# Mask and unit-matrix matmuls without a reader ahead of TensorE's waits in a two-block transformer kernel

### What is the reference?

```python
h = layer_norm(x, ln0_g, ln0_b)
proj = h @ w_in + b_in
y_na = neighbourhood_attention(qa, ka, va, na_rpb) @ w_branch_na
y_swa = windowed_gqa_with_sink(qb, kb, vb, swa_sink) @ w_branch_swa
mixed = sigmoid(ga) * y_na + sigmoid(gb) * y_swa
h = layer_norm(ALPHA * h + mixed @ w_out + b_out, ln1_g, ln1_b)
u = square(relu(h @ w_ff1 + b_ff1))
x = layer_norm(ALPHA * h + u @ w_ff2 + b_ff2, ln2_g, ln2_b)
for layer in range(2):
    h = rms_norm(x, mix_pre_g[layer])
    m = pool_mixer(h, pool_w[0], pool_scale[0]) if layer == 0 \
        else swa_sink_attention(rope(h @ w_q), kk, vv, sinks) @ w_o
    x = x + rms_norm(m, mix_post_g[layer])
    f = conv_glu_ffn(rms_norm(x, ffn_pre_g[layer]), ...)
    x = x + rms_norm(f, ffn_post_g[layer])
```

### What was edited?

A helper `keep_busy` issues the mask matmul of the second attention a given number of times into a PSUM bank that nobody reads before it is started anew. It is called in seven places with 6 to 32 repeats; at the start TensorE multiplies the unit matrix by itself 32 times.

```diff
+            def keep_busy(bank, count):
+
+                for _ in range(count):
+                    m(bank[:, 0:P + T], ident_bf[:, :], mask2_bf[:, :], start=True, stop=True, skip_group_check=True)
+
...
                 pe.wait_ge(x_new, 4 * b + 1)
                 turn_half(res, 0, 0, False)
+                if k_post == MIXPOST0:
+                    keep_busy(aux, 7)
                 if k_post != MIXPOST1:
                     pe.wait_ge(post_gained, {MIXPOST0: 4, FFNPOST0: 8}[k_post])
                 pe.wait_ge(x_new, 4 * b + 2)
                 turn_half(res, 0, 1, False)
+                if k_post == MIXPOST1:
+                    keep_busy(wo_bank[0][0], 8)
                 pe.wait_ge(x_new, 4 * b + 3)
...
             pe.wait_ge(const_ready, 1)
+            for _ in range(32):
+                m(aux[:, 0:P], ident[:, :], ident[:, :], start=True, stop=True, skip_group_check=True)
...
                 attend1(2 * p)
 
+            keep_busy(down[2], 11)
             for q in range(1, 4):
                 for o in range(4):
                     branch_tile(q, o)
...
             for t in range(TT):
+                if t:
+                    keep_busy(wout_bank[0][0], 11)
                 for q in range(2):
                     pe.wait_ge(ln1_ready, 2 * t + q + 1)
                     turn_half(s_tok, t, q, t == 1)
...
             last_sums(U_FF + 2 * PAIRS1 - 2, [(j % 3, j + 1) for j in (PAIRS1 - 2, PAIRS1 - 1)])
+            keep_busy(aux, 32)
             pe.wait_ge(band_landed, 16)
...
             ins.then_inc(unit_done, 1)
+            keep_busy(aux, 24)
             turn_new(MIXPOST0)
...
                     out_chunk(u, DC - 1, (t,))
+            keep_busy(down[2], 6)
             turn_new(MIXPOST1)
```

### What does the profiler show before the change?

The page is one execution under the profiler, slowest core; times in us unless marked ns, Lnnn a source line. Parts: engine busy times, 40 slices in busy tenths (PEclk is TensorE's granted clock), DMA queues, the critical chain, the costliest instruction groups (busy, mean ns, idle before and its releaser), DMA issues.

```text
span 910.1 us, 15494 instructions
## 1 busy us (share of the span) xinstructions
PE 848.9 (93%) x6073; PEld 787.8 (87%) x6073; DVE 622.7 (68%) x815; ACT 468.8 (52%) x679; POOL 141.0 (15%) x132
## 2 busy tenths in 40 slices
PE   4998998998999999977999999999988699999997
PEld 4997887998899999967999999979777699999996
DVE  6866665669755555677777677778762777767776
ACT  5544667235444444454555455574664555545552
POOL 2261111006100000021111212000121011121110
PEclk9999999999999999988999999999999999999999
DMA  7962233562665555524355545445240345554541
GB/s 285 307 227 94 94 130 105 184 231 98 226 256 184 184 184 187 202 83 171 138 199 187 200 173 188 165 167 185 94 139 1 143 141 185 183 214 158 185 178 47
DMA packets 23064, 152.55 MB, mean 168 GB/s; under 512 B 2443, under 2 KB 3683, under 8 KB 5475
## 3 DMA queue, kind: packets, MB, share of 16 engines
q1 hardware_dynamic: 21648, 145.44, 45.0%
q10 hardware_dynamic: 1363, 6.37, 1.9%
HBM read 150.71 MB, written 1.09 MB: 167 GB/s over the span
## 4 chain that ended last, share of the span: by engine, by line
PE 67%; DVE 7%; ACT 2%; issue 1%; POOL 0%; DVEq 0%; POOLq 0%; ACTq 0%
PE up L976 13%; PE up L978 13%; PE up L977 13%; PE down L982 6%; PE down L983 6%; PE down L984 6%; DVE w_lo L1503 2%; PE up L1012 1%; PE down L1047 1%; PE down L1045 1%; PE down L1182 1%; PE down L1424 1%; PE down L1051 1%; PE up L1448 1%; DVE mid L1769 1%
## 5 line engine op out<-in xcount | busy, mean ns | idle before, releaser
L976 PE MATMUL up<-x_lo,w_hi 128*128 128x256 f32 x1248 | 356.1, 285 | 1.8 <-DVE w_lo L1503 1.8
L1503 DVE TENSOR_TENSOR w_lo<-w,w_hi 128x2048 fp32r<-128x2048 f32 x131 | 304.1, 2326 | 78.2 <-ACT w_hi L631 78.1
L977 PE MATMUL up<-x_hi,w_hi 128*128 128x256 f32 x1248 | 353.3, 283 | 0.0
L978 PE MATMUL up<-x_hi,w_lo 128*128 128x256 f32 x1248 | 353.3, 283 | 0.0
L631 ACT ACTIVATE w_hi<-w 128x2048 fp32r<-128x2048 f32 x132 | 251.5, 1907 | 71.4 <-PE down L984 27.4
L976 PEld LDWEIGHTS up<-x_lo,w_hi 128*128 128x128 f32 x1248 | 239.7, 192 | 4.2 <-DVE w_lo L1503 2.6
L977 PEld LDWEIGHTS up<-x_hi,w_hi 128*128 128x128 f32 x1248 | 239.7, 192 | 1.2
L978 PEld LDWEIGHTS up<-x_hi,w_lo 128*128 128x128 f32 x1248 | 239.5, 192 | 0.0
L982 PE MATMUL down<-w_hi,mid 128*128 128x512 f32 x256 | 100.1, 391 | 0.7 <-DVE w_lo L1503 0.7
L983 PE MATMUL down<-w_hi,mid 128*128 128x512 f32 x256 | 100.0, 391 | 0.0
L984 PE MATMUL down<-w_lo,mid 128*128 128x512 f32 x256 | 99.6, 389 | 0.0
(11 more groups left out here) (243 smaller groups left out, 1062.4 us busy)
## 6 DMA issues: line engine op xcount, KB each, us to landing
w<-w_stream SPq DMA_DIRECT2D x134, 1024.0 KB, 4.7
gates<-vec_store ACTq DMA_DIRECT2D x5, 1024.0 KB, 5.6
region<-rpb SPq DMA_DIRECT2D x2, 768.0 KB, 12.1
gates<-x_in SPq DMA_DIRECT2D x2, 512.0 KB, 4.3
result<-res SPq DMA_DIRECT2D x4, 256.0 KB, 2.0
con<-consts SPq DMA_DIRECT2D x1, 801.0 KB, 6.4
proj<-bands ACTq DMA_DIRECT2D x1, 544.0 KB, 3.9
gates<-vec_store ACTq DMA_DIRECT2D x1, 512.0 KB, 3.6
```

Of the source, the lines that this page charges most:

```text
L976: m(out_ap, w_hi[slot][:, w_cols:w_cols + P], xl, start=first, stop=False, skip_group_check=True)
L977: m(out_ap, w_hi[slot][:, w_cols:w_cols + P], xh, start=False, stop=False, skip_group_check=True)
L978: return m(out_ap, w_lo[slot][:, w_cols:w_cols + P], xh, start=False, stop=last, skip_group_check=True)
L1503: v.tensor_tensor(lo_of(n), w32[s][:, :], hi_of(n).bitcast(F32), ALU.subtract).then_inc(w_lo_ready, 1)
```

### What were the times without the change?

| | |
|---|---|
| time before, median of 3 runs | 914.12 us (911.68 to 914.93) |
| time of the profiled execution | 911.93 us |
| its span | 910.1 us |
| mean granted TensorE clock | 0.985 |
| PE busy | 848.9 us (93%), 6073 matmuls |
| DVE (VectorE) busy | 622.7 us (68%) |
| ACT (ScalarE) busy | 468.8 us (52%) |
| POOL (GpSimd) busy | 141.0 us (15%) |
| chain that ended last | PE 67%, DVE 7%, ACT 2% |

### Faster or slower?

The edit hardly moved the run time (-0.45%).

The changed kernel takes 908.8 us (median of 5 runs, 906.9 to 909.17), the kernel before 914.12 us. The ratio is 0.9955, with a 95% interval from 0.9939 to 0.9971: 4.1 us less of 914.12 us (2.7 to 5.6 us). The two medians alone differ by 5.3 us; the text goes by the ratio.

A forecast was written before the change was run, and what follows sets the result against it. The prediction took TensorE, busy for 93% of the span, to bound the kernel. Its stage gains summed to 4.15 us of 914.1 us, giving 910.0 us, with a range from 906.5 to 913.5 us.

The forecast's parts named there:

- branch products: At the branch, three matmuls take 0.65 us instead of 0.36 us for five chunks, nobody else is waited for: 1.5 us gained.
- bands: Pooling bands: first half ends 1.6 us earlier, but the second waits for VectorE's scaling, so 0.6 us gained.
- first gated block: Turning into this block: first unit 1.8 us shorter, but the spread behind it waits for VectorE's variance, so 1.4 us gained.
- LayerNorm 1: At LayerNorm 1, VectorE is full, so only 0.35 us gained.
- last gated block: Turning into the last block: TensorE already waits for w_lo behind it, so nothing gained.
- start: Kernel start: the 16 transposes at 0.2 us each get faster, but ScalarE paces what follows, so 0.3 us gained.
- half its granted clock: After waits at block turnovers, TensorE was said to run at about this rate for three to six microseconds.
- The caps: At each stage, the gain is limited by whoever feeds TensorE next, such as VectorE's scaling at the bands.
- The way to the other side: Repeats at half clock overrun two waits and the start, about 12 us, giving 926 us; slower by over 0.5%: 0.08.

### Why was the prediction right, and where a step was off?

The prediction was 910.0 us, 4.15 us less than before, from six stages; measured were 908.8 us and 4.1 us by the ratio. Its mechanism holds: the change does not end the waits of TensorE sooner, it keeps the granted clock up over them. That the sum met the ratio within 0.1 us is in part luck, as the paragraph on the single trace below shows.

**Main cause.** Behind the waits ahead of the pooling bands and of the first gated block, the granted clock of the kernel before was 0.50 (the 1.2 GHz level), after TensorE had stood empty for 5.7 us and 4.5 us. With 32, 24 and 7 mask matmuls in these waits it stays at 1.00 (2.4 GHz), and the two stages took 27.14 us instead of 28.93 us. A kernel with these three groups alone took 910.0 us against 913.27 us, a ratio of 0.996 (0.9945 to 0.9976), where the whole change has 0.9955; its mean granted clock was 0.989 to 0.994 in ten executions against 0.978 to 0.985 in fifteen. With all seven groups cut to a quarter, without the start block, the clock was at half again behind both waits in its trace and the ratio was 0.9991 (0.9975 to 1.0008).

**The sizes, stage by stage.**

| stage | predicted gain, us | by the two traces, us |
|---|---|---|
| branch products | 1.5 | 9.03 - 7.57 = 1.46 |
| bands | 0.6 | 8.41 - 7.76 = 0.65 |
| first gated block | 1.4 | 20.52 - 19.38 = 1.14 |
| LayerNorm 1 | 0.35 | 12.67 - 12.42 = 0.25 |
| last gated block | 0 | 15.94 - 15.94 = 0 |
| start | 0.3 | 9.91 - 9.48 = 0.43, then 7.24 - 5.76 = 1.48 lost |

Without the loss in the last row, the six gains by the traces sum to 3.93 us. The term that was most too large is the first gated block: its first unit was to get 1.8 us shorter and went from 7.20 to 5.99 us, as the low stretch ended at 421 us, before the unit did. The prediction's "half its granted clock" is to be read as a granted clock of one half. The gains at the two large waits are not firm, as they come from one execution each: a kernel that had both of the large waits empty as before, with only the start block added, took 28.29 us for the bands and the first gated block, so the gain there is 1.15 us against it and 1.79 us against the kernel before.

The caps were read rightly. At the bands TensorE gets its first half done sooner and then waits 1.21 us for VectorE's second scaling; ahead of the last block's w_lo the wait grows from 0.42 to 0.86 us and nothing is gained.

**What was off: the start.** The prediction gave it 0.3 us and looked no further than the next unit. The unit matrices do make the 16 transposes quicker, but the second unit still waits for VectorE's w_lo, so the wait ahead of it grows from 0.74 to 1.70 us, and in the traced execution the clock fell right behind it: the second unit took 1.48 us longer. The step that failed is that low stretches were only taken away in the sum, and none was allowed for behind a wait that grows. The fall is not fixed to the start block: a kernel with that block alone had the same wait of 1.70 us and no fall behind it, and took 0.9989 (0.9977 to 1.0002) of the time before.

The same shows behind LayerNorm 1. Where its wait is filled, in part or whole, the next one, for w_lo, is 1.70 us instead of 0.53 to 1.05 us, and in three of the four kernels that fill it whole (not in the trace of the changed kernel), and in the one that fills a quarter, the feed-forward behind it took 181.2 us instead of 180.65 us. There the group won 0.25 us at most and the fall behind it cost 0.54 us. Two kernels left that wait empty, had a low stretch there as the kernel before, and still took 12.42 us and 12.43 us, so the 0.25 us is not shown to be the group's doing.

**What was off: a single trace taken for the kernel.** The two traced executions differ by only 2.76 us, the ratio says 4.1 us. The prediction's 4.15 us left out two things of opposite sign: the 1.48 us lost at 22 us, and whatever the kernel before loses on average beyond its traced execution. The kernel before ranged from 910.1 to 915.1 us in 33 executions, and the mean granted clock goes along with it: of these, the eight at 0.985 averaged 911.3 us, the seven at 0.978 averaged 914.9 us. The trace read for the prediction was of 0.985. Four of the six kernels of the experiments lost 1.4 to 2.7 us behind the empty wait of 3.1 us ahead of the last block's spread, and two of them 1.2 us at the entry of the second attention; the traces of before and after show neither. Some of that is probably in the average of the kernel before; it is not shown, as only one execution of it was traced. The Trainium skill, page "TensorE: Matmul & The Clock Gate", section "Part 1: The HAM clock gate", says that the window by which the clock is gated runs freely and does not restart with the kernel, and that the point at which the clock changes therefore varies from run to run. The traces agree with that as far as they go: one and the same wait of 3.1 us has a fall behind it in four of seven of them.

**The way to the other side** did not come: it had the repeats run at half the clock and overrun the waits by about 12 us (its three terms add up to 11.4 us). The mask matmuls ran at 0.163 us each (0.17 us had been estimated), 32 of them in 5.37 us of 5.71 us. The unit matrices did start at half rate, but ended at 10.6 us, ahead of the first transposes.

**What stays open.** The kernel with the three groups alone was 2.0 us shorter by the spans of two traces and 3.7 us by the ratio (2.2 to 5.0 us); whether the rest is chance, or a change of the moments at which later falls come, was not settled. Filling the wait ahead of the second unit gave 0.9962 (0.9947 to 0.9977), filling the one ahead of the last spread 0.9946 (0.9925 to 0.9968): neither can be told from the changed kernel. The wait of 2.71 us in the first attention was left empty in every kernel, and in all eight traces the clock fell to 0.50 there; the stage took 72.4 to 74.5 us, and what filling it would bring was not measured.

### What carries over to other kernels?

Work without a reader pays first in the longest waits. Where 3.5 to 5.7 us of a wait stayed empty, the clock fell in every trace, six waits in three kernels; in this kernel it also fell at one wait of 2.7 us each time, and now and then behind shorter ones. Three groups of repeats brought a gain like that of all seven and the start block. Take the price of the low stretch from what feeds TensorE next, since the two stages shortened only by 0.65 and 1.14 us, although TensorE had worked in them at half clock for about 10 us. When TensorE gets quicker ahead of a wait that another engine ends, that wait grows, and the fall can move there. Where single executions spread by 5 us, read the mean granted clock of each beside its time before taking one trace for the kernel.

### What did the runs show of the hardware that was not expected?

- Low stretches come and go behind the same wait, and one kernel's mean granted clock goes from 0.978 to 0.985 between its executions. Behind 3.1 us of empty wait the clock fell in four of seven traces and cost 1.4 to 2.7 us; behind 2.1 us at the branch in two of three (1.46 us); behind 1.70 us ahead of the second unit in one of three (1.48 us); at the entry of the second attention, where TensorE waits only 1.2 us, in two of eight (1.2 us). These are traces of different kernels, one of each, that do not differ at the wait in question.
- At the start the granted clock is shown as 1.00 from 0 us, but the 32 unit-matrix matmuls (64 records) left 11 records in the window from 2 to 4 us and 20 in that from 6 to 8 us. The first transposes, 16 in 3.17 us before, took 1.72 us behind the block, both from their start to that of the next matmul. So at the start of a kernel the column does not show the half rate; the spacing does:

```profile
2.00:4.00 2.00, 2.00 (x11) 2.00 (x11) 0.00 (x0) 0.02 (x1) 0.00 (x0) 1.00 0.94 297
4.00:6.00 2.00, 2.00 (x15) 2.00 (x15) 1.48 (x3) 0.00 (x0) 0.00 (x0) 1.00 0.99 381
6.00:8.00 2.00, 2.00 (x20) 2.00 (x19) 1.49 (x5) 0.00 (x0) 0.35 (x1) 1.00 0.94 346
```
